# S5 mixer: identity transposes ahead of the injection, block moves placed among the table copies, another order of weight splits and gate

## The edit

TensorE issues 64 transposes of the identity into the second injection bank ahead of the first injection. VectorE moves block 2 between the two kinds of table copies, block 3 ahead of the signed copies and block 4 behind them; ScalarE begins at block 5. VectorE splits the second half of the first weight panel ahead of the second half's skip products, ScalarE loads the sigmoid's table ahead of the gates, and the two halves of the third panel's split stand on either side of the first gate, on both engines. `moved` counts the moves anew.

```diff
--- before.py
+++ after.py
@@ -526,6 +526,11 @@
         j_root, j_small, j_spread = sem("join_root"), sem("join_small"), sem("join_spread")
         j_step, x_updated, x_normed = sem("join_step"), sem("x_updated"), sem("x_normed")
         h_shifted, h_rounded, h_split_ready = sem("h_shifted"), sem("h_rounded"), sem("h_split_ready")
+
+        def keep_busy(pe, dst, n):
+
+            for _ in range(n):
+                nc.tensor.transpose(dst[:, 0:P], ident[:, :], ident[:, :])
 
         class Join:
 
@@ -2535,17 +2540,18 @@
                         src = self.raw[:, i].rearrange("p s (q k g) -> p s q g k", q=4, k=2)[:, :, qt]
                         dst = self.tab[:, i].rearrange("p s (q g k) -> p s q g k", q=4, k=2)[:, :, qt]
                         V.tensor_copy(dst, src).then_inc(self.placed, 1)
-                dve.wait_ge(self.placed, 2 + 8)
+                self.move_injected(dve, V.tensor_copy, 2)
+                dve.wait_ge(self.placed, 3 + 8)
                 for a, slot in ((0, 0), (2, BLK - 1)):
                     V.tensor_copy(self.lab[:, a, :, 0], self.tab[:, 0, slot, :]).then_inc(self.placed, 1)
                     V.tensor_copy(self.lab[:, a, :, 1], self.tab[:, 0, slot, :]).then_inc(self.placed, 1)
                     V.tensor_copy(self.lab[:, a + 1, :, 0], self.tab[:, 1, slot, :]).then_inc(self.placed, 1)
                     V.tensor_scalar(self.lab[:, a + 1, :, 1], self.tab[:, 1, slot, :], -1.0, None, ALU.mult).then_inc(self.placed, 1)
-                dve.wait_ge(self.placed, 2 + 16)
+                self.move_injected(dve, V.tensor_copy, 3)
+                dve.wait_ge(self.placed, 4 + 16)
                 for a in range(2):
                     V.tensor_copy(self.signed[:, a], self.lab[:, 2 + a, 0:32]).then_inc(self.placed, 1)
-                for n in range(2, 4):
-                    self.move_injected(dve, V.tensor_copy, n)
+                self.move_injected(dve, V.tensor_copy, 4)
                 blocks = 2 * CH // BLK
 
                 def inside(gs):
@@ -2576,7 +2582,8 @@
                         self.split_values(dve, 0)
                         dve.wait_ge(self.y_summed, self.summed(3))
                         self.collect(V.tensor_copy, 3, self.moved_dve)
-                        self.up.split.remain(dve, 0, 0)
+                        for half in range(2):
+                            self.up.split.remain(dve, 0, half)
                     dve.wait_ge(self.y_summed, 3 * (hf + 1))
                     for j in range(4):
                         k = 4 * hf + j
@@ -2585,12 +2592,13 @@
                             V.scalar_tensor_tensor(self.yk[:, k, 4 * z:4 * z + 4], h_split[:, 4 * z:4 * z + 4, k, 1, :], vcol("s5_d", k), src,
                                                    ALU.mult, ALU.add).then_inc(self.skipped, 1)
                 mods.vector(dve, (self, "turns"))
-                self.up.split.remain(dve, 0, 1)
                 self.split_values(dve, 1)
                 for half in range(2):
                     self.up.split.remain(dve, 1, half)
                 for c in range(KD):
-                    if c % 2 == 0:
+                    if c == 0:
+                        self.up.split.remain(dve, SPLIT, 0)
+                    elif c % 2 == 0:
                         self.up.split.ahead(self.up.split.remain, dve, c)
                     dve.wait_ge(self.gate, c + 1)
 
@@ -2602,7 +2610,9 @@
                     last.then_inc(self.glu, 1)
                     if c:
                         self.post.cross(dve, c - 1)
-                    if c % 2:
+                    if c == 0:
+                        self.up.split.remain(dve, SPLIT, 1)
+                    elif c % 2:
                         self.up.split.ahead(self.up.split.remain, dve, c)
                     if c == 5:
                         for panel in range(2):
@@ -2690,7 +2700,7 @@
 
             def moved(self, n):
 
-                return n + 1 + (18 if n >= 2 else 0)
+                return n + 1 + (0, 0, 8, 16)[n] if n < 4 else n + 1 + 18
 
             def inject(self, pe, n):
 
@@ -2728,6 +2738,8 @@
                 last.then_inc(self.e_summed, 1)
 
             def tensor(self, pe):
+
+                keep_busy(pe, bank[self.INJECT[1]], 64)
                 for n in range(self.NB + 1):
                     if n < self.NB:
                         self.inject(pe, n)
@@ -2775,9 +2787,9 @@
             def scalar(self, act):
                 copy = lambda dst, src: nc.scalar.activation(dst, src, ACT.Copy)
                 for n in range(self.NB):
-                    if n == 3:
-                        act.wait_ge(self.placed, self.moved(3))
-                    if 3 <= n < self.NB - 1:
+                    if n == 4:
+                        act.wait_ge(self.placed, self.moved(4))
+                    if 4 <= n < self.NB - 1:
                         self.move_injected(act, copy, n + 1)
                     act.wait_ge(self.e_summed, self.turned(n))
 
@@ -2822,19 +2834,24 @@
                 for half in range(2):
                     self.up.split.round(act, 1, half)
                 mods.scalar(act, (self, "turns"))
+                preload(ACT.Sigmoid)
 
                 def take(c):
                     act.wait_ge(self.glu, c + 1)
                     self.post.move(act, c, Y[:, c, :])
                 for c in range(KD):
-                    if c % 2 == 0:
+                    if c == 0:
+                        self.up.split.round(act, SPLIT, 0)
+                    elif c % 2 == 0:
                         self.up.split.ahead(self.up.split.round, act, c)
                     self.up.summed(act, c, 1)
                     if c >= 2:
                         act.wait_ge(self.glu, c - 1)
                     nc.scalar.activation(self.sig[:, c % 2, :], self.up.bank(c, 1)[:, 0:LAT], ACT.Sigmoid,
                                          bias=vcol("s5_b_glu", KD + c)).then_inc(self.gate, 1)
-                    if c % 2:
+                    if c == 0:
+                        self.up.split.round(act, SPLIT, 1)
+                    elif c % 2:
                         self.up.split.ahead(self.up.split.round, act, c)
                     if c >= 1:
                         take(c - 1)
```

## The program it belongs to

```python
def s5_scan(u, lam_bar, b_bar, h0, reverse):
    bu = jnp.einsum('bngc,gsc->bngs', u.astype(jnp.complex64), b_bar)
    a = jnp.broadcast_to(lam_bar, bu.shape)
    a_cum, xs = lax.associative_scan(_lin_rec, (a, bu), axis=1, reverse=reverse)
    return xs if h0 is None else xs + a_cum * h0[:, None]

# for each direction: context scan, its last state into the latent scan
y_lat = y_lat + jnp.einsum('bngs,gcs->bngc', xs_lat, c_mat).real.reshape(B, L, D)

def glu(y, dtype):
    g = jax.nn.gelu(y.astype(dtype), approximate=False)
    a, b = jnp.split(g @ w_glu + b_glu, 2, axis=-1)
    return a * jax.nn.sigmoid(b)
```

## Baseline

| | |
|---|---|
| median of 3 runs | 2127.68 us (2125.67 to 2129.32) |
| the profiled execution's own time | 2128.39 us |
| its span | 2126.6 us |
| PE busy | 2023.1 us, 95% of the span |
| DVE busy | 1229.8 us, 58% |
| ACT busy | 890.6 us, 42% |
| TensorE clock, mean granted share | 0.982 |

### Profiler output for the unedited kernel

How to read it: one execution, slowest core, us unless ns; L and a number is a source line. 1 busy time by engine, 2 the same in 40 slices (tenths; PEclk the granted TensorE clock), 3 DMA queues, 4 the chain that set the end, 5 groups by cost and what they waited for, 6 DMA issues and landing times.

```text
span 2126.6 us, 32366 instructions
## 1 busy us (share of the span) xinstructions
PE 2023.1 (95%) x13489; PEld 1619.7 (76%) x13489; DVE 1229.8 (58%) x2055; ACT 890.6 (42%) x1469; POOL 166.4 (8%) x255
## 2 busy tenths in 40 slices
PE   6999999999999989999999999999668999999998
PEld 4775566777777767776768888887357999789997
DVE  5232553555656647667664665764986645656454
ACT  3432334433332354214454433334645544545444
POOL 0000100102101101001000210021230000000000
PEclk9999999999999999999999999999989999999999
DMA  8434441446444556443333443343984655434552
GB/s 309 161 115 161 143 149 48 157 158 193 165 173 170 188 163 213 159 158 129 100 104 115 122 146 102 124 134 98 338 320 164 213 183 185 160 109 142 184 181 100
DMA packets 227247, 342.18 MB, mean 161 GB/s; under 512 B 9591, under 2 KB 190626, under 8 KB 224861
## 3 DMA queue, kind: packets, MB, share of 16 engines
q1 hardware_dynamic: 216064, 310.27, 42.3%
q0 software_dynamic: 10320, 29.58, 4.8%
q10 hardware_dynamic: 716, 0.26, 0.0%
HBM read 317.66 MB, written 24.51 MB: 161 GB/s over the span
## 4 chain that ended last, share of the span: by engine, by line
PE 87%; DVE 6%; ACT 2%; DMA 2%; POOL 1%; issue 1%; SPq 1%; ACTq 0%; DVEq 0%; POOLq 0%
PE bank L935 25%; PE bank L936 23%; PE bank L937 23%; PE bank L402 3%; PE bank L1850 1%; PE bank L1419 1%; PE bank L2214 1%; PE bank L631 1%; DMA ring<-mla_w_in 1%; PE bank L621 1%; PE bank L2092 1%; DVE arena L701 1%; PE bank L1393 1%; PE bank L1809 1%; PE bank L2892 1%
## 5 line engine op out<-in xcount | busy, mean ns | idle before, releaser
L935 PE MATMUL bank<-h_hi,w_hi 128*128 128x512 f32 (+1 forms) x1480 | 510.8, 345 | 10.9 <-DVE h_lo L705 6.1
L937 PE MATMUL bank<-h_hi,w_lo 128*128 128x512 f32 (+1 forms) x1480 | 504.2, 341 | 0.0
L936 PE MATMUL bank<-h_lo,w_hi 128*128 128x512 f32 (+1 forms) x1480 | 504.1, 341 | 0.0
L896 DVE TENSOR_TENSOR w_lo<-ring,w_hi 128x1024 fp32r<-128x1024 f32 (+1 forms) x282 | 323.7, 1187 | 300.2 <-ACT w_hi L889 300.1
L889 ACT ACTIVATE w_hi<-ring 128x1024 fp32r<-128x1024 f32 (+1 forms) x282 | 274.4, 1019 | 115.1 <-PE bank L937 106.4
L935 PEld LDWEIGHTS bank<-h_hi,w_hi 128*128 128x128 f32 x1480 | 282.5, 191 | 48.1 <-DVE h_lo L705 8.4
L937 PEld LDWEIGHTS bank<-h_hi,w_lo 128*128 128x128 f32 x1480 | 282.3, 191 | 32.2 <-issue 0.2
L936 PEld LDWEIGHTS bank<-h_lo,w_hi 128*128 128x128 f32 x1480 | 282.6, 191 | 29.5 <-issue 0.2
L935 PE MATMUL bank<-g_hi,w_hi 128*128 128x512 f32 (+1 forms) x704 | 241.2, 343 | 0.0
L936 PE MATMUL bank<-g_lo,w_hi 128*128 128x512 f32 (+1 forms) x704 | 237.0, 337 | 0.0
L937 PE MATMUL bank<-g_hi,w_lo 128*128 128x512 f32 (+1 forms) x704 | 236.7, 336 | 0.0
(11 more groups left out here) (390 smaller groups left out, 3178.3 us busy)
## 6 DMA issues: line engine op xcount, KB each, us to landing
ring<-ffn_w SPq DMA_DIRECT2D x120, 1024.0 KB, 5.1
mod_ring<-mod_w SPq DMA_DIRECT2D x88, 1024.0 KB, 7.0
ring<-ffn_w SPq DMA_DIRECT2D x16, 768.0 KB, 4.7
ring<-hy_w_in SPq DMA_DIRECT2D x12, 1024.0 KB, 5.2
arena<-mod_w SPq DMA_DIRECT2D x8, 1024.0 KB, 17.8
s_in_weights<-arena POOLq DMA_DIRECT2D x32, 256.0 KB, 3.1
s_out_weights<-arena POOLq DMA_DIRECT2D x16, 512.0 KB, 3.4
arena<-s_in_weights SPq DMA_DIRECT2D x8, 1024.0 KB, 7.5
```

Source lines behind the costliest of these rows:

```text
L896: last = unit.tensor_tensor(self.lo[:, i % SPLIT, c:c + w], self.w.slot(i)[:, c:c + w], self.hi[:, i % SPLIT, c:c + w].bitcast(F32), ALU.s ...
L935: nc.tensor.matmul(o, w[0], v[0], start=first, stop=False)
L936: nc.tensor.matmul(o, w[0], v[1], start=False, stop=False)
L937: return nc.tensor.matmul(o, w[1], v[0], start=False, stop=last)
```

## Measured

Change in run time: -0.37%.

The changed kernel takes 2120.72 us in the median of 6 runs (2119.06 to 2121.45), beside 2128.06 us (2125.67 to 2129.76, 6 runs) of the kernel before. The ratio is 0.9963 with a 95% interval of 0.9951 to 0.9975: 7.3 us faster, between 5.3 and 10.4. The profiled execution took 2120.79 us, its span is 2119.0 us, TensorE is busy 2026.9 us (96%), and its mean granted clock is 0.985 instead of 0.982.

What follows compares the result with a forecast made beforehand. TensorE is busy 95% of the span, so its waiting time counts. Savings of 0.8 (block moves) + 2.5 (third panel) + 0.5 (shorter wait after the skip products) = 3.8 us give 2123.9 us, range 2121.4 to 2126.4.

Steps and rivals of the forecast that it cites:

- the new order of splits in the gated projection: Gated projection: third panel loaded almost 3 us sooner saves TensorE's 2.5 us wait; lighter VectorE work shortens another by 0.5.
- The block moves: Start of the S5 mixer: block 2 moved earlier, blocks 3 and 4 right behind, brings states and end 0.8 us forward.
- the transposes cost nothing and give nothing: Before the S5 mixer's injection: 64 transposes take about 8 us, fit TensorE's 8.58 us wait; VectorE starts no earlier: 0 us.
- The rival named: S5 mixer start: half-clock transposes take some 16 us, injection 8 us late, about 5 reach the end: 2129 us; slower 0.03.
- The fourth panel coming late: Gated projection: fourth panel's load moves little and comes too late for an early TensorE; gain short by up to 1 us.

## Looking back

### Why the prediction was wrong

The prediction was 2123.9 us with a range of 2121.4 to 2126.4; measured were 2120.72 us, and 2121.03 in a second set. The direction was right; the gain was nearly twice the one predicted (7.3 against 3.8 us), and the term that had been put at nothing was the one that failed.

**The main cause of the gain** is the new order of splits in the gated projection, worth about half of it. The ring of weight panels has two slots, and the last piece of the first panel was split behind the skip products, which kept the third panel's load back. Split ahead of them, alone, it took the kernel from 2128.2 to 2126.1 us (ratio 0.9987), and TensorE's stop before the third panel fell from 2.51 to 0.31 us. With the gate taken ahead of the third panel's second half and the table loaded early, the ratio was 0.9983 (3.6 us, between 1.5 and 5.5). The prediction had 2.5 + 0.5 = 3.0 us for this; the pair of profiles shows 3.40. This step was right in mechanism and nearly in size.

**The block moves** were predicted at 0.8 us and give 0.74 in the pair of profiles (8.22 to 7.48 us from first copy to first scan product). What was missed is their condition: alone they gave nothing that can be seen (ratio 1.0001, 8.26 us), and in the changed kernel without its transposes the distance was 8.49 us. There TensorE came out of 8.7 us of idleness at half clock, and VectorE, which now asked sooner, waited 0.96 us for the next block. One thing stays open in this: the first 16 injections, which run before any of the moves can act, took 3.68 us in all three profiles with the moves and without the transposes ahead of the mixer, and 3.26 to 3.29 us in all three with neither. What made the clock come back later in the former is not known.

**The step that failed** is "the transposes cost nothing and give nothing". No cost is seen: they fill an idle stretch in 7.21 us. That they fit did not follow from the row used for it, where four take 0.66 us; at that rate 64 would take 10.6 us, more than the 8.58 us of the gap, and back to back they ran faster. What they give was put at nothing from one profile, in which the clock was back at 1505 us, just when VectorE began. Elsewhere it came back later: in the changed kernel without the transposes the injection of the next block took 1.62 us at half clock. Three comparisons put their worth at 3.4 us (alone), 2.3 us (beside the early split) and 0.9 us (in the whole change), by the ratios. Each ratio is known to about 2 us on either side, and the last difference could be zero by itself; 1 to 3 us is an estimate from the three together. They fall as the other changes come in, by less than their errors, and one trace shows a possible reason: with the transposes alone TensorE's stop before the third panel was 0.90 instead of 2.51 us, because the load landed sooner, and the early split removes that stop by itself. Some 0.8 to 1.0 us is seen at the start of the mixer when the moves are there (8.23 to 8.49 against 7.48 us). Without the transposes the changed kernel took 2122.16 us, which the predicted range would have held.

The other part may lie in the fourth layer's mixer: its second 16 matmuls took 5.41 us in all five profiles of kernels without any such transposes and 3.72 us in all six with them, 1.69 us less each time. That the transposes bring this is not shown. Two explanations were tried and are not borne out. It is not the time since the start of the program: a shift of 3 us by the gate order left it slow, and pushing the changed kernel back with 36 transposes left it fast. Nor is it the clock at the start of the S5 mixer: with 48 transposes placed later and a slow injection it was fast too. And in four of the six fast profiles TensorE did fall to the lower clock nearby, some 8 us earlier (granted clock 0.57 over 4 us, with 16 matmuls of the modulation at 1.93 instead of 1.07 us), where it cost 0.4 us at most against the two that did not. From the start of the small matmuls ahead of that modulation to the end of the second 16 it is 12.3 to 12.7 us in the six and 14.0 to 14.4 us in the five. So what differs is in part only where the lower clock falls, and that this is a draw of each execution stays the untested rival.

TensorE: Matmul & The Clock Gate of the Trainium skill (What's actually happening) says that the gate is throttled by default, that activity releases it, and that its observation does not start anew with the kernel. The first two agree with the start of the mixer here (0.50 of the clock behind 8.7 us of idleness, 1.00 when the transposes filled it). By the third, where the clock falls beside the work can differ between executions of one kernel. At the join behind the fourth mixer it does: the two profiles of the changed kernel have a granted clock of 1.00 and 0.66 there. At the late matmuls eleven profiles split without an exception, which a draw gives seldom; it is not excluded.

The sum by what was measured: 3.6 us (gate order), 0.7 us (moves), 0.9 to 3.4 us (transposes) make 5.2 to 7.7 us, and the kernel gained 7.3. The parts are not independent, and the terms carry errors as large as themselves: gate order and moves together, without the transposes, gave 6.0 us (3.8 to 7.9) beside the 3.8 predicted for them. So these two may have been sized too low as well; the runs do not decide it. The range also took the kernel's clock as given: on one chip the unchanged kernel ran between 2123.19 and 2130.57 us.

The rival named, that the transposes themselves run at half clock and delay the injection, did not come: they took 7.21 us at a granted clock of 1.00. The fourth panel coming late, for which up to 1 us was kept, showed once, as a wait of 0.40 us in the second profile of the changed kernel.

### What to carry to other kernels

Ask of each filling of TensorE's idle time not only whether the next wait hides it, but which later change needs the full clock behind that gap: in these traces the moves shortened the way to the first scan product only beside the transposes (7.48 us, against 8.2 to 8.5 without them). With a ring of two slots, the last piece that frees a slot belongs ahead of any work that is not needed sooner. And where stages are separated by gaps, one profile shows one draw of the clock; compare several executions of both kernels before giving a term of the sum the value zero.

### What the runs showed of the hardware

Adding instructions to TensorE can go with lost time where none of them stand. With the 64 transposes taken out of the changed kernel and 48 put into a later gap it took 2128.25 us, and 2122.16 us without the 48. In its profile the 48 fill 5.46 us of an idle stretch at 1533 us, and TensorE stopped for 3.19 us in the middle of a group at 1578 us without waiting for a semaphore; the same kernel without them shows 1.0 us and the kernel before 0.24 us of such idle time near 1582 us, the five profiles with the 64 transposes ahead of the mixer none. At that moment two weight panels of 1 MB were loading and the DMA engines were fully busy. That the stop is TensorE's own instructions arriving late behind those loads is an argument from the trace, which shows a packet of the instruction queue at 1578.4 us and another at 1582.4 us, and was not tested; the changed kernel has such a packet at 1580.1 us and does not stop. Runtime: NRT & Kernel Launch of the Trainium skill (Instruction fetch mechanics) says that each sequencer refills its instruction memory in blocks through a DMA queue of its own, and that this is mostly hidden; here, if it was this, it was not.
